# A hybrid decoder trunk on eight cores: the first RG-LRU segments beside the last chain of the delta rule, its gates one block later, in one program

## The edit

The two programs become one. The tasks of the RG-LRU get planned times too (marked "L") and are sorted into the delta rule's list. The first `NL` = 7 segments are planned 81/7 us apart from 25 us after the last projections' planned end; their projections and convolutions use the two banks that the delta rule's projections use. The output gates of a block stand beside the next block's segments. Buffers are laid out so that early RG-LRU buffers lie over delta rule buffers that are done, and each first use waits for the group of delta rule tasks (`ends`) that last used the space. The banks of the later stages and the order of weight loads change to suit.

```diff
+NL, TL = 7, 81.0
+def lru_times(t0):
...
+    at = []
+    for i in range(47):
+        g, s = i // 5, i % 5
+        at.append(t0 + (TL / NL * i if i < NL else TL + 5.2 * (i - NL) if g < 2 else TL + 16.0 + (6.0 if g > 2 else 1.5 * s) + 23.0 * (g - 2) + 5.2 * s))
     for i in range(40):
         g, s = i // 5, i % 5
         t, t1 = at[i], at[i + 1]
         put(t, "x", g, s)
         put(t - 1.0, "zi", g, s)
         put(t + 1.9, "za", g, s)
         put(t1 + 1.8, "cv", g, s)
-        put(t + 2.8 if s < 4 else t + 1.0, "gt", g, s)
-        put(t + 4.7 if s < 4 else t + 1.9, "sl", g, s)
-        put(t + 5.4 if s < 4 else t + 2.5, "gm", g, s)
         put(t1 + 3.0, "xh", g, s)
         put(t1 + 3.7, "xf", g, s)
         put(t1 + 4.9, "ri", g, s)
         put(t1 + 5.5, "th", g, s)
         put(t1 + 6.9, "b1", g, s)
+        if g == 0:
+            t = t0 + TL + 2.6 * s + (0.8 if s == 4 else 0.0)
+        elif g < 7:
+            t = at[i + 5] - 4.0 if g > 1 else at[10] + 4.2 * s
+        else:
+            t = at[39] + 2.0 * s + (1.6 if s == 4 else 0.0)
+        put(t + 2.8 if s < 4 else t + 1.0, "gt", g, s)
+        put(t + 4.7 if s < 4 else t + 1.9, "sl", g, s)
+        put(t + 5.4 if s < 4 else t + 2.5, "gm", g, s)
+    put(t0 - 5.0, "dl", 0, 0)
     for g in range(8):
-        t = 23.0 * (g + 1)
-        put(t - 6.0, "ea", g, 0)
-        put(t - 3.8, "a2", g, 0)
-        put(t + 7.0, "ea", g, 1)
+        t = at[5 * g + 5]
+        put(t - 6.0 if g else at[3], "ea", g, 0)
+        put(t - 3.8 if g else t0 + TL + 1.0, "a2", g, 0)
+        if g == 0:
+            put(at[6] + 7.0, "ea", 0, 1)
+            t = t0 + TL - 5.0
+        else:
+            put(t + 7.0, "ea", g, 1)
         put(t + 8.3, "a2", g, 1)
         for h in range(2):
             put(t + 11.6 + 0.2 * h, "sq", g, h)
             put(t + 12.8 + 2.4 * h, "bm", g, h)
             put(t + 15.0 + 2.8 * h, "sc", g, h)
             put(t + 17.5 + 4.1 * h, "ou", g, h)
...
 def gdn_order():
...
+    for t, task in lru_times(tp + 25.0):
+        put(t, "L", *task)
     return [task for t, i, task in sorted(when)]
...
 def phase_gdn(self, ph, first):
...
+        ends = dict(proj=[done("conv", 19, 1, 2), done("ssum", 19), done("dec", 19, 0)], kq=[done("co", 17, 1, 1), done("tr", 18, 1)],
+                    inv=[done("uw", 19, 0), done("wc", 19, 0), done("ub", 19, 0)], odd=[done("ub", 18, 1), done("wc", 18, 1)],
+                    all=[done("go", 19, 0), (s0_out, 64 * 8), (pgs_out, 16 * 4)])
...
                 for task in order:
+                    if task[0] == "L":
+                        if task in wide:
+                            free_bank(task)
+                        lru["pe"](e, q, task[1:])
+                        continue
...
+                out[1](e, q)
...
 def phase_lru(self, ph, order, ends, wbank):
...
             elif nm == "a2":
                 h = s
+                ended(q, "all")
                 q.wait_ge(*done("ea", g, h))
...
             if nm in ("x", "gt"):
                 c0, c1 = SEGS[s]
                 i = num[task] - 1
-                b, j = (i % 2, g % 2) if nm == "x" else (2 + i % 2, 2 + g % 2)
+                b, j = (wbank("x", g, s), g % 2) if nm == "x" else (6 + i % 2, 2 + g % 2)
                 q.wait_ge(w_in[0][j], 16 * (5 + g // 2))
-                if nm == "x" and i >= 2:
-                    q.wait_ge(*zc_done(i - 2))
-                q.wait_ge(S["gm"], i - 1 if nm == "gt" else 0)
+                if nm == "gt":
+                    ended(q, "all")
+                    q.wait_ge(S["gm"], i - 1)
...
```

More of the change, by code:

```diff
@@ L216, in gdn_order @@
             last = post(next_burst(t + 3.0) + 0.7, last, k, 0)
+    for t, task in lru_times(tp + 25.0):
+        put(t, "L", *task)
     return [task for t, i, task in sorted(when)]
-def lru_order():
+NL, TL = 7, 81.0
+def lru_times(t0):
     when = []
     def put(t, *task):
-        when.append((t, len(when), task))
-    at = [23.0 * (i // 5) + 5.2 * (i % 5) for i in range(42)]
+        when.append((t, task))
+    at = []
+    for i in range(47):
+        g, s = i // 5, i % 5
+        at.append(t0 + (TL / NL * i if i < NL else TL + 5.2 * (i - NL) if g < 2 else TL + 16.0 + (6.0 if g > 2 else 1.5 * s) + 23.0 * (g - 2) + 5.2 * s))
     for i in range(40):
@@ L253, in lru_order @@
             put(t + 17.5 + 4.1 * h, "ou", g, h)
+        t = at[5 * g + 5]
         if g < 7:
-            put(t - 13.0, "dl", g + 1, 0)
-        put(t + 1.2, "wl", g + 2, 0)
-    return [task for t, i, task in sorted(when)]
+            put(t - 13.0 if g else t0 - 4.0, "dl", g + 1, 0)
+        put(t + 1.2, "wx", g + 2, 0)
+        put((t + 24.2 if 0 < g < 7 else t + 1.2 if g else t0 + TL + 16.0), "wg", g + 2, 0)
+    return when
 class K:
@@ L278, in dsig, with reuse, check_counts @@
         return Sig(name, self.st.enter_context(self.nc.semaphore(name)), 0)
-    def end_phase(self):
-        self.idle += [(s.sem, s.base + s.n) for s in self.live]
-        self.live = []
+    def reuse(self):
+        self.idle += [(s.sem, s.base + n) for s, n in self.live]
+    def check_counts(self):
+        for s, n in self.live + self.x_in:
+            assert s.n == n, s.name
     def sb(self, ph, name, shape, dt=F32):
@@ L310, in build @@
                 self.phase_gdn(ph, first)
[L311 to L318, removed]
-        return nc
[L321 to L350, removed]
+            self.check_counts()
+        return nc
     def io(self):
@@ L654, in phase_gdn @@
             nm = task[0]
-            if nm in first:
+            if nm in first or nm == "L":
+                if nm == "L" and (task[1] == "x" or task[1] == "cv" and 5 * task[2] + task[3] < NL):
+                    wides.append(task)
                 continue
@@ L675, in phase_gdn @@
                  (1, 2): self.winr[48], (1, 3): self.winr[56]}
[L677 to L681, removed]
+        s0 = sb(ph, "s0", [128, 16, 128])
+        kdm = [sb(ph, "kdm%d" % i, [128, 4, 128], BF16) for i in range(2)]
+        wq32 = sb(ph, "wq32", [128, 2, 16, 2, 8])
+        wsq = sb(ph, "wsq", [128, 2, 128])
+        vn, qs = sb(ph, "gvn", [128, 2, 128], BF16), sb(ph, "gqs", [128, 2, 128])
+        ot = [sb(ph, "got%d" % i, [128, 4, 128]) for i in range(3)]
+        on, junk = sb(ph, "gon", [128, 4, 128], BF16), sb(ph, "gjk", [128, 2, 128], BF16)
+        s32, s16 = sb(ph, "s32", [128, 2, 128]), sb(ph, "s16", [128, 2, 128], BF16)
         kdec = [sb(ph, "gkd%d" % i, [128, 4, 128], BF16) for i in range(4)]
@@ L701, in phase_gdn @@
         row = [sb(ph, "grow%d" % i, [6, 2, 512], BF16) for i in range(2)]
+        kq, vf = [None] * 3, [None] * 2
+        for i in (2, 0, 1):
+            kq[i] = sb(ph, "gkq%d" % i, [128, 4, 2, 2, 128], BF16)
+            if i == 2:
+                vf = [sb(ph, "gvf%d" % i, [128, 4, 2, 128], BF16) for i in range(2)]
         sums = sb(ph, "gsum", [128, 16])
@@ L846, in zcopy @@
                 S[task[0]].up(copy(z[:, 0:176].rearrange("p (s t) -> p s t", t=11)[:, :, 3:11], p3))
+        ends = dict(proj=[done("conv", 19, 1, 2), done("ssum", 19), done("dec", 19, 0)], kq=[done("co", 17, 1, 1), done("tr", 18, 1)],
+                    inv=[done("uw", 19, 0), done("wc", 19, 0), done("ub", 19, 0)], odd=[done("ub", 18, 1), done("wc", 18, 1)],
+                    all=[done("go", 19, 0), (s0_out, 64 * 8), (pgs_out, 16 * 4)])
+        ph.close()
+        self.lru_out = sb(self.st, "lru_out", [128, KC, TT], BF16)
+        with ExitStack() as later_ph:
+            lru = self.phase_lru(later_ph, order, ends, lambda *task: wide[("L",) + task] % 2)
+        self.reuse()
+        with ExitStack() as later_ph:
+            out = self.phase_out(later_ph, lru["done"])
         with nc.Block() as block:
@@ L880, in _ @@
                 q.wait_ge(pgs_out, 16 * 4)
+                out[4](e, q)
             @block.gpsimd
@@ L1429, in _, with phase_lru @@
                                         in_=self.bank(6, 0, 256).rearrange("p (s a t) -> p a s t", a=2, t=8)))
-    def phase_lru(self, ph):
+                out[2](e, q)
+    def phase_lru(self, ph, order, ends, wbank):
         sb, sig = self.sb, self.sig
-        order = lru_order()
+        order = [task[1:] for task in order if task[0] == "L"]
         V, W, w_in = self.vecs, self.W, self.w_in
@@ L1444, in phase_lru, with sgate, slots @@
             num[task] = num[task[0]]
+        ra, bb, sg = [None] * 3, [None] * 3, [[None, None], [None, None]]
+        def sgate(i, h):
+            return sb(ph, "lsg%d_%d" % (i, h), [128, 1024 + 128 * h])
+        def slots(which):
+            for i in which:
+                ra[i], bb[i] = (sb(ph, "l%s%d" % (n, i), [128, 1152]) for n in ("a", "b"))
+        mm = [sb(ph, "lm%d" % h, [128, 1024 + 128 * h]) for h in range(2)]
+        sg[1][1] = sgate(1, 1)
+        sb(ph, "lpad", [128, 384])
+        slots((1, 2))
         dg = [sb(ph, "ldg%d" % i, [128, 4, 128], F32R) for i in range(2)]
@@ L1449, in phase_lru, with ended, cbank, slot_ended @@
```

(186 more changed lines are left out.)

220 lines of the change are left out of this document (39 added, 181 removed).

## The program it belongs to

```python
u = rms_norm(x, norm_pre);  z = u @ w_in
lru_x, lru_gate, gdn_qkv, gdn_gate, gdn_b, gdn_a, m_lru, m_gdn = split(z)
# RG-LRU
xc = causal_depthwise_conv(lru_x, ...) + lru_conv_b
r, ig = sigmoid(blockdiag(xc, wa) + ba), sigmoid(blockdiag(xc, wx) + bx)
a = exp(8 * r * log_sigmoid(a_logit))
b = sqrt(1 - a * a) * ig * xc            # first element: plus a * h0
h = associative_scan(a, b)               # h[t] = a[t] * h[t-1] + b[t]
lru_out = h * silu(lru_gate)
# delta rule, in chunks
o, S = gated_delta_rule_chunked(q, k, v, g, beta, S0)
gdn_out = rms_norm(o) * gdn_norm_w * silu(gdn_gate)
merged = sigmoid(m_lru) * (lru_out @ w_br_lru) + sigmoid(m_gdn) * (gdn_out @ w_br_gdn)
y = x + rms_norm(merged @ w_out, norm_post)
```

## Where the time went without the edit

| | |
|---|---|
| time, median of 3 runs | 1510.27 us (1509.12 to 1511.39) |
| the profiled execution's own time | 1514.58 us |
| its span on the slowest core (core 2) | 1513.0 us |
| spans of the eight cores | 1498.2 to 1513.0 us |
| TensorE busy | 1245.1 us (82%) |
| VectorE busy | 806.5 us (53%) |
| ScalarE busy | 794.9 us (53%) |
| GpSimd busy | 587.4 us (39%) |

### Profiler output for the unedited kernel

How to read it: one execution, slowest core, us unless ns; L and a number is a source line. 1 busy time by engine, 2 the same in 40 slices (tenths; PEclk the granted TensorE clock), 3 DMA queues, 4 the chain that set the end, 5 groups by cost and what they waited for, 6 DMA issues and landing times. The chain is left out here.

```text
span 1513.0 us, 29897 instructions; the slowest of 8 cores (1498.2 to 1513.0 us)
## 1 busy us (share of the span) xinstructions
PE 1245.1 (82%) x8988; PEld 773.2 (51%) x9102; DVE 806.5 (53%) x1584; ACT 794.9 (53%) x1770; POOL 587.4 (39%) x884
## 2 busy tenths in 40 slices
PE   4799777788877798877888875697887799999996
PEld 3456565565555565554565564443343344544443
DVE  6436666346667356666456576357677631212235
ACT  6456656456657456656356563186776711111156
POOL 4244462435462434462444351223323322322146
PEclk9999998889999889989889986599998899999998
DMA  7500021011022020031020041101001123331077
GB/s 214 116 2 3 2 42 46 5 57 30 2 38 49 6 71 17 1 46 42 12 79 2 2 85 30 59 15 29 15 15 29 25 46 57 58 54 29 1 227 270
DMA packets 46886, 72.81 MB, mean 48 GB/s; under 512 B 3924, under 2 KB 25660, under 8 KB 46556
## 3 DMA queue, kind: packets, MB, share of 16 engines
q0 software_dynamic: 12096, 23.63, 10.3%
q1 hardware_dynamic: 34636, 47.26, 10.2%
HBM read 75.35 MB, written 19.15 MB: 62 GB/s over the span
## 5 line engine op out<-in xcount | busy, mean ns | idle before, releaser
L1009 PE MATMUL ps<-s_xn,s_w 128*128 128x512 bf16 (+1 forms) x1212 | 264.7, 361 | 42.5 <-ACT s_gzb L1330 10.1
L1009 PEld LDWEIGHTS ps<-s_xn,s_w 128*128 128x128 bf16 x1280 | 114.6, 102 | 145.6 <-issue 60.9
L1234 DVE TENSOR_TENSOR s_gpy<-ps,s_gpy 128x512 bf16<-128x512 f32 (+1 forms) x200 | 134.1, 677 | 97.4 <-PE ps L1091 96.0
L1024 PE MATMUL ps<-s_gzb,s_gdg 128*128 128x512 f32 (+1 forms) x480 | 137.5, 412 | 8.7 <-ACT s_gkq L1349 2.8
L1568 PE MATMUL ps<-s_xn,s_w 128*128 128x512 bf16 (+1 forms) x624 | 138.2, 368 | 5.4 <-PEq L848 4.5
L1855 DVE SCALAR_TENSOR_TENSOR s_mt<-s_ms,ps 128x512 f32<-128x512 f32 (+1 forms) x80 | 48.3, 608 | 173.4 <-PE ps L1792 173.3
L1830 ACT ACTIVATE s_ms<-ps 128x512 f32<-128x512 f32 (+1 forms) x80 | 42.2, 534 | 187.1 <-PE ps L1792 173.5
L1792 PE MATMUL ps<-s_xn,s_w 128*128 128x512 bf16 (+1 forms) x626 | 124.0, 350 | 0.7
L1091 PE MATMUL ps<-s_gpy,s_gpt 128*128 128x128 bf16 x784 | 82.9, 232 | 34.8 <-ACT s_gpy L1385 20.6
L926 POOL TENSOR_TENSOR s_gsq<-s_gkq 128x512 bf16<-128x512 bf16 (+1 forms) x80 | 73.0, 913 | 99.1 <-ACT s_gkq L1349 99.0
L1737 POOL TENSOR_TENSOR s_merged<-s_mt 128x512 bf16<-128x512 f32 (+1 forms) x40 | 44.1, 1104 | 173.1 <-DVE s_mt L1855 172.5
(11 more groups left out here) (272 smaller groups left out, 2849.4 us busy)
## 6 DMA issues: line engine op xcount, KB each, us to landing
s_w<-winr POOLq DMA_DIRECT2D x64, 256.0 KB, 5.1
s_xt<-xp SPq DMA_DIRECT2D x16, 512.0 KB, 5.5
s_xn<-xp SPq DMA_DIRECT2D x16, 512.0 KB, 6.7
yp<-s_xn SPq DMA_DIRECT2D x16, 512.0 KB, 4.4
o_sgs<-s_s SPq DMA_DIRECT2D x28, 256.0 KB, 2.2
s_w<-wbl POOLq DMA_DIRECT2D x8, 256.0 KB, 7.4
s_w<-wbg POOLq DMA_DIRECT2D x8, 256.0 KB, 8.1
s_wout<-wout POOLq DMA_DIRECT2D x1, 2048.0 KB, 15.7
```

The costliest lines, as they stand in the source:

```text
L1009: i = e.matmul(self.bank(b, 0, c1 - c0), lhsT=W[hh][j][:, kk, :], rhs=self.xn[:, kk, c0:c1], start=(kk == 0), stop=(kk == KC - 1))
L1024: i = e.matmul(dst, lhsT=dg[hh][j][:, i4, :], rhs=src, start=(i4 == 0), stop=(i4 == 3))
L1234: S[nm].up(e.tensor_tensor(out=py[x][lv % 2][:, 0:n, 1, :], in0=v3(self.bank(half(x, 0), 0, n * 128)), in1=py[x][(lv - 1) % 2][:, 0:n, 1, ...
```

## A guess before measuring

The prediction took a serial chain of small products and evictions, with no engine full, to set the tail's length. Savings of 30 + 2 us less 8 us charged gave 24 us: 1486 us, between 1468 and 1506 us.

## Timing with the edit

Slower: a run takes 0.54% more time than it did.

The change makes the kernel slower: 1519.11 us (median of 4 runs) beside 1509.69 us before, a ratio of 1.0054 with a 95% interval of 1.0040 to 1.0068. The profiled execution took 1516.64 us, its span on the slowest core (core 3) is 1515.1 us.

A forecast was written before the change was run, and what follows sets the result against it.

The forecast's parts named there:

- Nothing is full in the tail, the moved work needs engines that stand idle there.: Delta rule's tail, 920 to 980 us: TensorE busy 35 of 60 us, others less; early segments' products need engines idle there.
- I charge 8 us: Delta rule's tail: inserted products delay the serial chain through in-order queues; one projection takes 3.41 us, total charge 8 us.
- the five segments I counted: Delta rule's tail: about five of the seven early segments were expected to stand in it, the last ones behind it.
- First scan some 8 us after the tail, 30 us saved: Start of the recurrence: block 0's first scan comes some 8 us after the tail instead of 38 us, 30 us saved.
- 2 us from the boundary: Program boundary before the recurrence: joining gives perhaps 2 us more, since the last state's stores are still waited for.
- The block stays at 28.75 us: Recurrence rounds: later gates only shift work and leave its amount in a block unchanged, so each block keeps 28.75 us.
- nothing charged for the later gates: Recurrence blocks: moving output gates later only shifts work, so its cost was set at nothing.
- The other side: Tail pays in full: 42 us on the chain overspend the 32 us saved by 10, giving 1520 us; slower had chance 0.11.

## Afterwards

### Why the prediction was wrong

I forecast 1486 us (1468 to 1506), and the kernel went from 1509.69 to 1519.11 us. The main cause: the early segments of the RG-LRU lengthen the delta rule's tail, from its last projection to its last product, by more than they save behind it. With the seven early segments put behind the tail, and the planned order of the first blocks fitted to that, the stretch from the delta rule's last projection to the output stage takes 291.0 us; with them in the tail it takes 306.4 us, 15.4 us more: 25.2 us in the tail, less 16.9 us up to the first scan, and 7.1 us more in the rounds after it, the stretch from the first scan to the output stage.

- **"Nothing is full in the tail, the moved work needs engines that stand idle there."** The first half is true and the second does not follow. Each engine takes its list strictly in order, and the delta rule's chain passes through all four engines: its state step through TensorE, VectorE and GpSimd, its norm and the products of the sample tokens through ScalarE. In one such step VectorE was free at 948.1 us and its operand for the delta rule was ready at 947.5, but an early product stood first in its list, which waited for a Tanh and a table load; the step went on at 950.14.
- **"I charge 8 us" to the tail, for every product put into it.** This is the term that failed: it measured 28.0 us (67.8 to 95.8), 25.2 of them from the early segments. More stood in it than the five segments I counted: seven projections (19.1 us of TensorE), six convolutions and six pairs of gate products (12.7 us). With the early projections cut to one of eight matmuls the tail lost 7.7 us, with the granted clock falling from 0.73 to 0.61 at the same time; with ScalarE kept on one table (seven loads of 1.28 us fewer) it lost 3.7 us; with both 11.0 us; with most of the early work on 64 of 512 columns, both cuts included, 17.3 us. The last 7.9 us stay with hand-offs and the operations left wide, and how they split is open. I had priced one kind of operation, the projection, and left out ScalarE, whose table changes between the delta rule's Ln and Exp and the early Tanh.
- **"First scan some 8 us after the tail, 30 us saved", and 2 us from the boundary.** The direction was right, the size was not: from the delta rule's last product to the first scan 42.5 us became 19.4, 23.1 saved instead of 32. I had named the wait for the last state stores, and did not count it there: the first output gate of block 0 waits for the last store and starts 6.6 us after the delta rule's last product; the gate's projection then takes 3.57 us, as long as one at the lower clock, and table loads for the root and for Tanh stand before the scan.
- **"The block stays at 28.75 us", nothing charged for the later gates.** The settled rounds became shorter, 27.27 us, but the end became longer. Without early segments the six rounds from the first block's scan to the seventh's took 163.9 us instead of 172.3, and from there to the output stage 20.2 us instead of 15.4, where the last block's own output gates now stand behind its segments: 184.1 instead of 187.8 us in all. With the early segments it was 191.2 us, and 5.4 of the 7.1 us more are one round, from the second to the third block's first scan (32.9 instead of 27.5 us, medians of the cores). It holds the same work; TensorE waits 4.76 us in it for an output gate's product that stands on VectorE behind a scan of 4.22 us. The round stayed at 32.4 to 32.9 us (medians again) in every run with early segments, however little work they held, so it goes with the order planned for these blocks; another order was not tried.
- **The other side.** I named what happened, that the tail pays and the gain is overspent, with 1520 us. That this lies close to the 1519.11 measured is luck: its two sizes were both too large (42 us paid and 32 saved; measured 28.0 paid and 23.1 - 3.4 = 19.7 saved). I gave slower only 0.11.

What the rest of the change does was hidden by this: one program with the gates a block later and no early segments is 6.9 us shorter than before over the same stretch (297.9 to 291.0): the tail 2.8 us longer, the start up to the first scan 6.2 shorter, the rounds 3.7 shorter. How much of that is the joined program and how much the gates was not tried apart.

### What to carry to other kernels

Idle time on every engine is no room for work when a serial chain passes through all of them in strict order: before filling it, go along the chain and count, for each moved operation, which queue it stands in ahead of a chain step and what that operation itself waits for, ScalarE's table included. A transfer into a cold start is worth only what it shortens at the end of the next stage, so count the work that cannot move (here block 0's gates and their wait for the last stores), and look at the order in which the next rounds are left. Judge such a change by the lengths of stages over all cores, not by one span.

### What the runs showed that I had not expected

- Filling the tail did not bring TensorE to the higher of its two levels (1.2 and 2.4 GHz) and keep it there: the granted clock was 0.74, 0.77, 0.59 and 0.65 in the four windows of the longer tail, beside 0.62, 0.50 and 0.52 before. Projections of one shape took 1.89 us at one place and 3.62 at another. Over the whole tail of one core the granted clock was 0.73 with the early segments, 0.61 without them, and 0.61 with their projections cut to an eighth; with that cut the convolutions became slower, 583 instead of 464 ns a matmul. Less work in one operation made its neighbour dearer, so a run that leaves work out did not price that work alone.
- A change of ScalarE's table showed as one load of 1.28 us and nothing else: the load begins 0.02 us after the activation ahead of it ends (988.50 and 988.52 us), and the next activation starts at 989.81. The Trainium skill, page "ScalarE: Activation LUTs", section "What ACT_TABLE_LOAD costs", gives 1283 ns for the load, as measured here, and about 1380 ns more for a drain; the trace has no such gap on either side.
